# First FFN chunk multiplied before the layer norm's deviation is known

**Profiler page.** How to read it: one execution, slowest core, us unless ns; L and a number is a source line. 1 busy time by engine, 2 the same in 40 slices (tenths; PEclk the granted TensorE clock), 3 DMA queues, 4 the chain that set the end, 5 groups by cost and what they waited for, 6 DMA issues and landing times.

```text
span 1904.6 us, 28271 instructions
## 1 busy us (share of the span) xinstructions
PE 1730.1 (91%) x10437; PEld 1481.7 (78%) x10437; DVE 1338.7 (70%) x2150; ACT 963.8 (51%) x1295; POOL 51.1 (3%) x74
## 2 busy tenths in 40 slices
PE   5999887979999999979997889879999999999991
PEld 4997455969999999969984457758888888888880
DVE  7796677474444543477977675469888888888886
ACT  4335665252221122123336664158888888888882
POOL 0000000000000000000000000020000000000002
PEclk8999897889999999999999877989999999999995
DMA  3740111112222222215421111349999999999974
GB/s 153 204 138 12 45 67 45 56 34 89 83 73 89 88 78 79 67 45 149 117 88 45 67 34 41 135 185 362 379 379 376 378 378 377 377 381 377 376 320 160
DMA packets 73301, 329.84 MB, mean 173 GB/s; under 512 B 16115, under 2 KB 29107, under 8 KB 55475
## 3 DMA queue, kind: packets, MB, share of 16 engines
q1 hardware_dynamic: 64530, 301.08, 43.2%
q0 software_dynamic: 6800, 23.38, 3.6%
q10 hardware_dynamic: 1872, 4.06, 0.5%
HBM read 309.70 MB, written 22.85 MB: 175 GB/s over the span
## 4 chain that ended last, share of the span: by engine, by line
PE 78%; DVE 15%; ACT 3%; issue 3%; DMA 1%; POOL 0%; ACTq 0%; DVEq 0%; SPq 0%
PE ps L1553 32%; PE ps L1858 19%; PE ps L1879 10%; DVE x L1071 3%; PE ps L1691 2%; PE ps L1589 2%; PE ps L1711 2%; PE ps L1522 2%; PE ps L1661 1%; PE ps L1576 1%; ACT parena L806 1%; DVE parena L1025 1%; DVE w_middle L1018 1%; PE ps L1864 1%; DVE x L1171 1%
## 5 line engine op out<-in xcount | busy, mean ns | idle before, releaser
L795 ACT ACTIVATE w_high<-w 128x1024 fp32r<-128x1024 f32 x82 | 87.0, 1061 | 266.0 <-PE ps L1553 264.7
L1858 PE MATMUL ps<-mixed_high,hidden_low 128*128 128x512 f32 x576 | 188.7, 399 | 2.9 <-DVE hidden_low L1428 2.5
L1858 PE MATMUL ps<-h_high,hidden_low 128*128 128x512 f32 (+1 forms) x576 | 161.2, 358 | 0.0
L1308 DVE TENSOR_TENSOR parena<-parena,ps 128x576 f32<-128x576 f32 x22 | 16.6, 754 | 184.6 <-PE ps L1553 181.6
L1553 PE MATMUL ps<-h_high,w_high 128*128 128x288 f32 x672 | 143.7, 296 | 0.0
L1553 PE MATMUL ps<-h_high,w_low 128*128 128x288 f32 x672 | 143.6, 296 | 0.0
L1553 PE MATMUL ps<-h_low,w_high 128*128 128x288 f32 x672 | 143.6, 296 | 0.0
L913 ACT ACTIVATE mixed_high<-w 128x2048 fp32r<-128x2048 f32 x74 | 139.1, 1912 | 6.3 <-DMA w<-in_moe_gu 4.0
L1553 PE MATMUL ps<-hidden_low,w_high 128*128 128x288 f32 x608 | 131.5, 298 | 0.0
L1858 PEld LDWEIGHTS ps<-mixed_high,hidden_low 128*128 128x128 f32 x576 | 108.5, 188 | 29.0 <-issue 2.6
L1071 DVE SCALAR_TENSOR_TENSOR x<-uext,par,x 128x512 f32<-128x512 f32 x240 | 124.5, 519 | 8.5
(11 more groups left out here) (357 smaller groups left out, 4017.2 us busy)
## 6 DMA issues: line engine op xcount, KB each, us to landing
w<-in_moe_gu SPq DMA_DIRECT2D x61, 2048.0 KB, 8.6
carena<-in_moe_dn SPq DMA_DIRECT2D x48, 1024.0 KB, 7.5
w<-in_split_w SPq DMA_DIRECT2D x82, 512.0 KB, 3.6
w<-in_w_in SPq DMA_DIRECT2D x32, 512.0 KB, 4.3
bias<-in_moe_dn SPq DMA_DIRECT2D x12, 1024.0 KB, 8.9
w<-in_moe_gu_last SPq DMA_DIRECT2D x12, 1024.0 KB, 8.0
parena<-sorted_rows POOLq DMA_DIRECT2D x12, 512.0 KB, 9.7
bias<-in_moe_dn SPq DMA_DIRECT2D x12, 512.0 KB, 10.7
```

Of the source, the lines that this page charges most:

```text
L795: done(nc.scalar.activation(piece_parts[p % 4][0], piece_raw[p % 4], ACT.Copy), w_high)
L1858: last = M(PS[:, 2 + c % 2, 0:n], x_[:, k, :], w[:, k, :], start=(k == j == 0), stop=(k == KD - 1 and j == 2))
```

**Starting point.**

- median of 3 runs: 1908.29 us (1904.11 to 1909.65)
- profiled execution: 1906.16 us, its span 1904.6 us, granted clock 0.942
- busy: PE, PEld, DVE, ACT: 1730.1 (91%), 1481.7 (78%), 1338.7 (70%), 963.8 us (51%)
- first FFN matmul (fg0.0): starts at 414.16 us
- first matmul of fg1.0: starts at 428.54 us, the next pair at 428.81
- first square (ACT): starts at 397.44 us
- Sqrt of the variance (ACT, 128 x 576): 0.74 us
- table load before the first Silu: 1.28 us

**Computes.**

```python
def trunk_layer(h, ...):
    mix = concatenate([y_conv, o_att, y_pool]) @ w_out + b_out
    h = layer_norm(ALPHA * h + mix, ln1_g, ln1_b)
    h = layer_norm(ALPHA * h + ffn(h), ln2_g, ln2_b)
# layer_norm: (x - mean) / sqrt(var + 1e-5) * g + b over the 1024 features
# ffn, layer 0: swiglu, silu(h @ w_gate) * (h @ w_up) @ w_down, hidden width 2816
# ffn, layer 1: top 2 of 8 experts, each a swiglu of width 1408
```

**Modification.** The products fg0, fu0, fg1 and fu1 of chunk 0 take as input the centred rows times gamma, without the reciprocal deviation and without beta. Two more columns that hold beta are appended to the second half (290 columns instead of 288), so that one PSUM column holds weights times beta. VectorE multiplies a finished product by the reciprocal deviation when it takes it out of PSUM; the beta product enters as a bias of the Silu for the gate and as an added scalar for the up product. The variance matmuls come after fg0.0 and fu0.0. The normalised h, with its high and low part, is made behind that, for chunk 1 and the residual. The high and low raw parts lie in arenas that are free at that time.

```diff
@@ -84,9 +84,12 @@
         out += [(f"o{m}.{l}", "dve") for m in range(KD)]
-        out += [(f"lm1.{l}", "lnc"), (f"lv1.{l}", "act")]
+        out += [(f"lm1.{l}", "lnc")]
+        if l == 1:
+            out += [("lv1.1", "act")]
         if l == 0:
-            for c in range(NFC + 1):
+            out += [("fg0.0", "dve"), ("fu0.0", "dve"), ("lv1.0", "act"), ("fg1.0", "dve"), ("fu1.0", "dve")]
+            for c in range(1, NFC + 1):
                 if c < NFC:
...
@@ -210,6 +216,14 @@
         piece_parts = [(WHI[:, D * i:D * (i + 1)], WLO[:, D * i:D * (i + 1)]) for i in range(4)]
+        WIDE = TOK + 2
+        raw_high = [MHI[:, WIDE * k:WIDE * (k + 1)] for k in range(KD - 1)] + [CUE[:, CW - 1:CW - 1 + WIDE]]
+        raw_low = ([CKV[:, WIDE * k:WIDE * (k + 1)] for k in range(3)] + [GHI[:, 4 * TOK + WIDE * k:4 * TOK + WIDE * (k + 1)] for k in range(3)]
+                   + [CVG[:, WIDE * k:WIDE * (k + 1)] for k in range(2)])
+        last_two = lambda t, at, n: t[:, at:at + WIDE * n].rearrange("p (k n) -> p k n", n=WIDE)[:, :, TOK:WIDE]
+        beta_high = [(last_two(MHI, 0, KD - 1), slice(0, KD - 1)), (last_two(CUE, CW - 1, 1), slice(KD - 1, KD))]
+        beta_low = [(last_two(CKV, 0, 3), last_two(MHI, 0, 3), slice(0, 3)), (last_two(GHI, 4 * TOK, 3), last_two(MHI, 3 * WIDE, 3), slice(3, 6)),
+                    (last_two(CVG, 0, 1), last_two(MHI, 6 * WIDE, 1), slice(6, 7)), (last_two(CVG, WIDE, 1), last_two(CUE, CW - 1, 1), slice(7, KD))]
         silu = PA[:, 4 * TOK:5 * TOK]
...
@@ -872,18 +891,34 @@
                 if l == 0:
-                    deviations("lm1.0", "lv1.0", h)
                     before = ln_before["lm1.0"][1]
+                    wait_z("o7.0")
+                    act.wait_ge(out_state, 16 * 8)
+                    for to, ks in beta_high:
+                        done(nc.scalar.activation(to, beta(ks), ACT.Copy), beta_ready)
+                    for k in range(KD):
+                        act.wait_ge(ln_centered, before + k + 1)
+                        done(nc.scalar.activation(raw_high[k][:, 0:TOK], h[:, k, :], ACT.Copy, scale=par("g1", 0, k)), raw_high_ready)
+                    squares("lm1.0", h, KD, sq)
+                    split_high(0, pieces_of["fg0", 0] + 4)
+                    split_high(0, pieces_of["fu0", 0] + 4)
+                    deviation("lv1.0", std)
                     for k in range(KD):
                         act.wait_ge(ln_scaled, before + k + 1)
                         done(nc.scalar.activation(h_parts[0][:, k, :], h[:, k, :], ACT.Identity, bias=par("b1", 0, k)), h_high)
+                    for m in range(2):
+                        split_high(0, pieces_of["fg1" if m == 0 else "fu1", 0] + 4)
+                        act.wait_ge(z_free["dve"], freed(f"fg{m}.0"))
+                        done(nc.scalar.activation(silu, silu, ACT.Silu, bias=SM[:, 20 + m:21 + m]), silu_ready)
                     for k in range(KD):
                         act.wait_ge(h_low, k + 1)
                         done(nc.scalar.activation(h[:, k, :], h[:, k, :], ACT.Identity, bias=par("b1", 0, k)), ln_out)
-                    for c in range(NFC + 1):
+                    for c in range(1, NFC + 1):
                         for m in range(2 if c < NFC else 0):
                             wait_z(f"fg{m}.{c}")
-                            if 2 * c + m >= 1:
+                            if c == 1 and m == 0:
+                                act.wait_ge(hid_low, 2)
+                            else:
                                 act.wait_ge(z_free["dve"], freed(f"fu{1 - m}.{c - 1 + m}"))
...
@@ -1291,14 +1326,69 @@
                     split_low(l, pieces_of["o", m, l] + 4)
-                norm(f"lm1.{l}", f"lv1.{l}", h, lambda k: par("g1", l, k))
+                if l == 1:
+                    norm("lm1.1", "lv1.1", h, lambda k: par("g1", 1, k))
                 if l == 0:
+                    dve.wait_ge(out_kv, 16 * 6)
+                    dve.wait_ge(out_state, 16 * 8)
+                    wait_z("lm1.0")
                     for k in range(KD):
+                        done(V.tensor_tensor(flat(h[:, k, :]), flat(h[:, k, :]), pair("lm1.0"), ALU.subtract), ln_centered)
+                    dve.wait_ge(beta_ready, 2)
+                    for to, high, ks in beta_low:
+                        done(V.tensor_tensor(to, beta(ks), high.bitcast(F32), ALU.subtract))
+                    for k in range(KD):
+                        dve.wait_ge(raw_high_ready, k + 1)
+                        done(V.scalar_tensor_tensor(out=raw_low[k][:, 0:TOK], in0=h[:, k, :], scalar=par("g1", 0, k),
+                                                    in1=raw_high[k][:, 0:TOK].bitcast(F32), op0=ALU.mult, op1=ALU.subtract), raw_low_ready)
+                    for k in (2, 4, 6):
+                        pair_up("lm1.0", k)
+                    split_low(0, pieces_of["fg0", 0] + 4)
+                    split_low(0, pieces_of["fu0", 0] + 4)
+                    dve.wait_ge(z_free["act"], freed("lv1.0"))
+                    done(V.reciprocal(std, std))
+
+                    def shift(name, to):
+                        done(V.tensor_copy(to, PS[:, z_pair(name) + 1, HALF:HALF + 1]))
+
+                    def gate(m):
+                        wait_z(f"fg{m}.0")
+                        shift(f"fg{m}.0", SM[:, 20 + m:21 + m])
+                        free_z(V.tensor_tensor(flat(silu), pair(f"fg{m}.0"), flat(std), ALU.mult))
+
+                    def lift(m):
+                        wait_z(f"fu{m}.0")
+                        shift(f"fu{m}.0", SM[:, 22 + m:23 + m])
+                        free_z(V.tensor_tensor(flat(hid), pair(f"fu{m}.0"), flat(std), ALU.mult))
+
+                    def first_hidden(m):
+                        dve.wait_ge(silu_ready, m + 1)
+                        done(V.scalar_tensor_tensor(out=hid, in0=hid, scalar=SM[:, 22 + m:23 + m], in1=silu, op0=ALU.add, op1=ALU.mult))
+                        hi, lo = (part[:, 0, m, :] for part in hid_parts)
+                        done(V.tensor_copy(hi, hid))
+                        done(V.tensor_tensor(lo, hid, hi.bitcast(F32), ALU.subtract), hid_low)
+
+                    gate(0)
+                    lift(0)
+
+                    def scaled(k):
+                        done(V.scalar_tensor_tensor(out=h[:, k, :], in0=h[:, k, :], scalar=par("g1", 0, k), in1=std,
+                                                    op0=ALU.mult, op1=ALU.mult), ln_scaled)
+
+                    scaled(0)
+                    for k in range(KD):
+                        if k + 1 < KD:
+                            scaled(k + 1)
                         dve.wait_ge(h_high, k + 1)
                         done(V.scalar_tensor_tensor(out=h_parts[1][:, k, :], in0=h[:, k, :], scalar=par("b1", 0, k),
                                                     in1=h_parts[0][:, k, :].bitcast(F32), op0=ALU.add, op1=ALU.subtract), h_low)
-                    dve.wait_ge(out_state, 16 * 8)
-                    for c in range(NFC + 1):
+                    first_hidden(0)
+                    gate(1)
+                    lift(1)
+                    split_low(0, pieces_of["fg1", 0] + 4)
+                    first_hidden(1)
+                    split_low(0, pieces_of["fu1", 0] + 4)
+                    for c in range(1, NFC + 1):
                         if c < NFC:
...
@@ -1762,30 +1855,44 @@
                                   split=(mixed_low, KD * l) if m == 0 else None)
-                norm(f"lm1.{l}", f"lv1.{l}")
+                if l == 1:
+                    norm("lm1.1", "lv1.1")
                 if l == 0:
-                    for c in range(NFC + 1):
-                        if c == 0:
-                            first = [(name, take(f"{name}.0"), pieces_of[name, 0]) for name in ("fg0", "fu0")]
-                            for k in range(KD):
-                                pe.wait_ge(h_high, k + 1)
-                                for name, b, p in first:
-                                    if k == 0:
-                                        pe.wait_ge(w_low, p + 1)
-                                    for j, w in enumerate(piece(p, k * P)):
-                                        for n, cols in halves():
-                                            M(PS[:, b + n, 0:HALF], w, h_parts[0][:, k, cols], start=(k == j == 0), stop=False)
-                            for name, b, p in first:
-                                for k in range(KD):
-                                    if name == "fg0":
-                                        pe.wait_ge(h_low, k + 1)
-                                    for n, cols in halves():
-                                        last = M(PS[:, b + n, 0:HALF], piece(p, k * P)[0], h_parts[1][:, k, cols], start=False, stop=(k == KD - 1))
-                                full(last)
-                        for name in (("fg0", "fu0") if c > 0 else ()) + ("fg1", "fu1") if c < NFC else ():
+                    mean_of_sum("lm1.0")
```

(44 more changed lines are left out.)

**Effect.** About level: a run takes 0.47% less time than it did.

The kernel after takes 1901.80 us, median of 7 runs (1897.41 to 1903.55), against 1909.65 (1904.11 to 1913.35) for 7 runs of the kernel before: 7.85 us less, ratio 0.9953 with a 95% interval of 0.9935 to 0.9971.

The account below looks back on a forecast made before the run. TensorE sets the time around the change and starves at the layer norm. The saving was summed as 15.8 - 5.4 - 2 - 0.6 - 0.3 = 7.5 us, giving 1900.8 us, 8 in 10 between 1896.5 and 1905.2.

Parts of the forecast that it names:

- Start of the products 15.8 us earlier: At the layer norm before the FFN: with the deviation out of the serial chain, the first FFN matmul comes 15.8 us earlier.
- The scaled copy: On ScalarE after the first centring: the scaled copy of tile 0 replaces the first square, at 397.44 us.
- The first two products take as long as before: First two FFN products of chunk 0: they take 14.4 us, slow clock at first, and end near 412.7.
- the low parts come just in time: During the first two products: eight low parts of 0.85 us, after eight centrings, are there by 410.4 us.
- The variance matmuls become visible, 5.4 us: Between the products of chunk 0: 20 variance matmuls at about 0.27 us, hidden in waiting before, give back 5.4 us.
- The pair of PSUM banks for fu1.0 is free in time: At fu1 of chunk 0: Sqrt, reciprocal and gate(0) take 5.8 us with waits against fg1's 6.4, fitting narrowly.
- the 290 columns instead of 288: In the products of chunk 0: the extra columns cost under 0.3 us, entered as 0.3 in the sum.
- The true h, with deviation and beta, is late for chunk 1, 2 us: Start of chunk 1: VectorE's scaling and low parts end near 438.5 us, TensorE wants the last at 436.5; 2 us lost.
- The weights of fg1.1, the third product of chunk 1, are late, 0.6 us: In chunk 1: Silu, its table load, first_hidden and gate(1) bring these weights near 446 us, about 0.6 us late.
- The 1.28 us table load ahead of Silu: On ScalarE in chunk 1: a 1.28 us table load for Silu, counted in the chain to fg1.1's weights.
- The shift reaches the end: Rest of the FFN after the stage: it is full TensorE work, so the 7.5 us shift should reach the end.
- The way to a slower kernel: Chunk 1: later VectorE work, clock down to 0.54, some 15 us lost instead of 2.6, near 1914 us; slower 0.06.

**Why the prediction was right, and where a step was off.**

The main cause is that TensorE starts the FFN products before the squares are summed, so that it no longer idles through the sums, the root, the reciprocal and the scaling. In the timeline the first FFN matmul follows the mean product by 3.25 us instead of 18.92, 15.67 us earlier. With the deviation still multiplied in at eviction, but the variance matmuls put back ahead of the products, it follows by 18.92 us again, and the kernel takes 1909.53 us against 1909.26 for the kernel before (ratio 1.0004, 0.999 to 1.0017). The multiplication at eviction permits the early start; with the sums first and the helper engines' order of the kernel after it gains nothing. That both delays are 18.92 us is chance: without the early start the chain behind the sums is 6.67 us shorter, and the sums end 6.67 us later, because ScalarE makes the raw high parts ahead of the squares. What the multiplication at eviction would bring with the squares first was not measured.

Point by point, the forecast was 1900.8 us (7.5 us less than 1908.3), the measured median 1901.80, 7.85 us under the 1909.65 of the kernel before:

- Start of the products 15.8 us earlier: measured 15.67. The scaled copy does take the place of the first square.
- The first two products take as long as before, and the low parts come just in time: 14.58 us against 14.38. The last low part is some 0.15 us late: the four matmul records that need the last two take 0.85 us, and 0.70 in the second product.
- The variance matmuls become visible, 5.4 us: this term was mis-sized, it measured 4.64. The forecast took 0.27 us a record from a group of four; in a row of 20 they come every 0.23. With every sum of squares made of twice as many matmuls, the stage grew by 4.87 us and the kernel took 1906.01 us, so the block stands fully on the path. The Trainium skill, "FP8 and Floating Point Precision", TensorE Precision Notes, gives true FP32 as four passes through the array; the trace bears that out roughly: one such matmul of 288 columns leaves two records and takes 0.46 us, 0.49 in the doubled block, which is 3.5 to 3.7 times the 0.133 us for a matmul of the split operands.
- The pair of PSUM banks for fu1.0 is free in time, with 0.6 us to spare: VectorE took fg0.0 out of it by 426.14 us, and fu1.0 starts at 426.73, as forecast. fg1 with fu1 took 13.07 us, 0.27 more than before the change; 0.21 of that is the first pair (0.48 us to the next instead of 0.27), so the 290 columns instead of 288 in half of the matmuls cost under 0.1, where the forecast allowed 0.3 for them.
- The true h, with deviation and beta, is late for chunk 1, 2 us: the waits and the slower restarts behind them cost 2.37 (fg0.1, the first product of chunk 1, took 8.77 us instead of 6.4). The last low part was done 45.5 us behind the last projection matmul, forecast 45.4.
- The weights of fg1.1, the third product of chunk 1, are late, 0.6 us: 0.48 (0.39 to its first matmul, 0.09 in the restart). As terms of the sum the two add up, 2.85 against 2.6; as something to save they are not separate, which the prediction does not say. Both stand on one chain, VectorE's queue with ScalarE's table load and Silu in it: with the first product of chunk 1 freed of the low parts, the wait for the weights grew from 0.25 to 2.79 us and nothing was won (1903.89 us). Only with the weights' low part moved up in VectorE's order as well did the stage shorten, by 2.17 us, to a kernel of 1899.21 us (with one product left without its deviation and beta).
- The 1.28 us table load ahead of Silu, which the prediction counted in the chain, is there in the kernel after, with the Silu starting 0.02 us behind it. The Trainium skill, "ScalarE: Activation LUTs", What ACT_TABLE_LOAD costs, gives about 1283 ns for the load, and the trace agrees; of the drain of some 1380 ns that it adds, this place shows nothing, and by it the first hidden tile would come some 1.4 us later than it did (an estimate from the page's figure).
- The shift reaches the end: the stage gave 7.71 us, the medians 7.85 (the interval of the ratio allows 5.5 to 12.4). That the sum of the forecast, 7.5, is so near is in part luck: the oversized variance (0.76 too much) was partly offset by the waits and small terms (0.55 too little).
- The way to a slower kernel, a fall of the granted clock in chunk 1, didn't occur: the idle time of TensorE there comes in four pieces of 0.16 to 0.66 us with matmuls between, and the granted clock stayed at 1.00. It is a real danger: with the first product of chunk 1 freed of the low parts, behind one gap of 2.79 us on the same chain the granted clock was 0.57 over 448 to 452 us, for 1.50 us more.

**What to carry to other kernels.**

A linear scale per token commutes with the product, so a product need not wait for the statistic behind it; the gain is the idle time of the matmul engine, less what was hidden in that idle time and now stands in the open (here 4.6 of 15.7 us) and less what the next consumer of the true value waits. What the helper engines do first counts too: here the squares stood behind the raw high parts, which is free only while the products do not wait for the sums. Read the new chain on the helper engines as one chain: two waits that end on the same queue add up in the time, but taking the first away only moves it to the second (0.25 to 2.79 us here). Where a wait is left, four short pieces with matmuls between (1.72 us in all) left the clock up here, and one gap of 2.79 us did not; one gap of 1.72 us was not tried.

**What the runs showed of the hardware that was not expected.**

- One idle gap of 2.79 us of TensorE, after long full work, was followed by a stretch at a granted clock of 0.57 (448 to 452 us; most of it at the lower level, 1.2 GHz, the rest at 2.4), with pairs of matmuls 0.48 us apart instead of 0.27; it cost 1.50 us on top of the gap. In the kernel after, the waits of 0.16, 0.65, 0.66 and 0.25 us in the same stretch left it at 1.00. The Trainium skill, "TensorE: Matmul & The Clock Gate", Why this matters for your kernels, advises against idle gaps between bursts of matmuls to avoid such drops; the trace agrees on the drop, though the gaps that the table names are somewhat longer than the 2.79 us that sufficed here.
- How long the first products run at the slow level differs between profiled executions of nearly the same code: 14.58 us for the two in the kernel after, 15.21 in the kernel that differs only in chunk 1, and 13.05, at a granted clock of 1.00, where the variance matmuls ran just ahead of them.
